# Weights by converting transfers issued ahead, and Fourier values kept as even and odd channel planes, in an eight-core two-layer trunk

## The diff under test

1. `_col_perm` orders the columns of `b_v` as the 128 even channels, then the 128 odd ones. `Bv` becomes two planes, `[2, NT, 128]`; POOL stores each group in two transfers with rows of 256 bytes (one more issue for each of 17 groups), and SP loads `f.X0` as `[64, 2, 64, 128]` in four transfers of the same size as before. The copies into `f.X0p` go; the first 128 matmuls read their stationary operand from `f.X0` with a step of 128 elements. The context part takes `CH` in place of `CHc`, with four matmuls of 256 columns in place of two, twice.
2. The `f` and `o` tiles move behind `p.W`. `G` lies over `X1` and `Y` over `M3`; SP therefore waits with the loads of `G` until the 256 matmuls of the second step are done.
3. In the fnet stage, behind the conversion of `fw`, POOL issues transfers that read f32 and write bf16: in layer 0 eight chunks of the next layer's projection matrix into `p.W`, then in each layer eight chunks of `w_out` into `o.W`. The weights stage of layer 1 goes, with its barrier, and so do the loads through `o.wst` and both multiplications of `w_out` by the gate.
4. In outp DVE multiplies each half tile by the gate out of PSUM and then adds the residual: two instructions in place of one, with a wait between them. PE takes a bank again after the multiplication.

```diff
     def pe(self, e):
         self.pe_mod(e)
         for l in range(DEPTH):
-            self.stage_end(e)
+            if l == 0:
+                self.stage_end(e)
...
+                if l > 0 and i == 0:
+                    e.wait_ge(s.w_pre.sem, s.w_pre.at(l, 8))
...
-                    e.dma_start(out=self.Bv[u:u + n, :].rearrange("(i p) c -> p i c", p=128),
-                                in_=p.BV[g % 2][:, 0:n4, :]).then_inc(sb, 16)
+                    for t in range(2):
+                        e.dma_start(out=self.Bv[t, u:u + n, :].rearrange("(i p) c -> p i c", p=128),
+                                    in_=p.BV[g % 2][:, 0:n4, t * 128:(t + 1) * 128]).then_inc(sb, 16)
...
-        for q in range(4):
-            e.dma_start(out=f.X0[:, q * 16:(q + 1) * 16, :], in_=bv[:, q * 16:(q + 1) * 16, :]).then_inc(s.ld_x.sem, 16)
+        for t in range(2):
+            bv = self.Bv[t, NC_:NT, :].rearrange("(r c) q -> r c q", c=64)
+            for q in range(2):
+                c = slice(q * 32, q * 32 + 32)
+                e.dma_start(out=f.X0[:, t, c, :], in_=bv[:, c, :]).then_inc(s.ld_x.sem, 16)
...
+        e.wait_ge(s.mm.sem, s.mm.at(l, 32 + self.nb2[l]))
         for a in range(0, TOUT[l], 4):
             b = min(a + 4, TOUT[l])
             e.dma_start(out=f.G[:, a:b, :], in_=self.Gs[a * 128:b * 128, 256:512].rearrange(
...
-        e.wait_ge(s.pd.sem, s.pd.at(l, 2))
-        e.wait_ge(s.pp.sem, s.pp.at(l, 1))
-        e.wait_ge(s.pa.sem, s.pa.at(l, 1))
+        e.wait_ge(s.ld_x.sem, s.ld_x.at(l, 4))
+        X0v = f.X0.rearrange("r t c q -> r (t c) q")
...
-                mm = e.matmul(bk[:, i * 128:(i + 1) * 128], lhsT=f.X0p[:, 4 * b + i, :], rhs=f.D1, start=True, stop=True)
+                mm = e.matmul(bk[:, i * 128:(i + 1) * 128], lhsT=X0v[:, :, 4 * b + i], rhs=f.D1, start=True, stop=True)
...
     def dve_fnet(self, e, l):
-        e.tensor_copy(out=X0pv[:, 0:32], in_=X0v[:, 0:32]).then_inc(s.pd.sem, 1)
-        e.tensor_copy(out=X0pv[:, 96:128], in_=X0v[:, 96:128]).then_inc(s.pd.sem, 1)
...
     def pool_fnet(self, e, l):
-        e.tensor_copy(out=X0pv[:, 32:64], in_=X0v[:, 32:64]).then_inc(s.pp.sem, 1)
         e.wait_ge(s.ld_w.sem, s.ld_w.at(l, 1))
         e.tensor_copy(out=f.fwb, in_=f.fwf).then_inc(s.fw.sem, 1)
+        if l + 1 < DEPTH:
+            for k in range(8):
+                e.dma_start(out=self.p.W[:, k, :], in_=self.L[l + 1]['wp'][k * 128:(k + 1) * 128, :]).then_inc(
+                    self.s.w_pre.sem, 16)
+        for k in range(8):
+            e.dma_start(out=self.o.W[k // 4][:, k % 4, :], in_=self.L[l]['wo'][k * 128:(k + 1) * 128, :]).then_inc(
+                self.s.o.ld_w.sem, 16)
...
     def pe_outp(self, e, l):
             if k == 1:
-                e.wait_ge(s.wd.sem, s.wd.at(l, 8))
-                if not last:
-                    e.wait_ge(s.wp.sem, s.wp.at(l, 8))
-                e.wait_ge(s.gb.sem, s.gb.at(l, 2 * nmod))
+                e.wait_ge(s.ld_w.sem, s.ld_w.at(l, 8))
...
                     if b >= 6:
-                        e.wait_ge(s.add.sem, s.add.at(l, b - 5))
+                        e.wait_ge(s.gx.sem, s.gx.at(l, b - 5))
...
     def dve_outp(self, e, l):
-        for k in range(8):
-            e.wait_ge(s.ld_w[k % 2].sem, s.ld_w[k % 2].at(l, k // 2 + 1))
-            e.tensor_tensor(out=o.W[0][:, k, :], in0=o.wst[k % 2], in1=o.GB[:, 0, :], op=ALU.mult).then_inc(s.wd.sem, 1)
...
-                e.tensor_tensor(out=o.xo[n % 3][:, h * 512:(h + 1) * 512], in0=ps[banks[b % 6]],
-                                in1=o.xt[n % 3][:, h * 512:(h + 1) * 512], op=ALU.add).then_inc(s.add.sem, 1)
+                e.tensor_tensor(out=o.xo[n % 3][:, c], in0=ps[banks[b % 6]], in1=o.GB[:, 1 if not last and n < 2 else 0, c],
+                                op=ALU.mult).then_inc(s.gx.sem, 1)
+                e.wait_ge(s.gx.sem, s.gx.at(l, b + 1))
+                e.tensor_tensor(out=o.xo[n % 3][:, c], in0=o.xo[n % 3][:, c], in1=o.xt[n % 3][:, c],
+                                op=ALU.add).then_inc(s.add.sem, 1)
```

More of the change, by code:

```diff
@@ L245, in sems @@
         s.m_ld = sig("m_ld", NMOD, 16)
-        s.w_ld = [sig("w_ld%d" % i, 4, 16) for i in range(2)]
-        s.w_act, s.w_pool = sig("w_act", 8), sig("w_pool", 8)
+        s.w_ld = [sig("w_ld%d" % i, [4, 0], 16) for i in range(2)]
+        s.w_pre = sig("w_pre", [0, 8], 16)
+        s.w_act, s.w_pool = sig("w_act", [8, 0]), sig("w_pool", [8, 0])
         s.p_nw = sig("p_nw", 2, 16)
@@ L319, in sems @@
         o.gcm, o.gb_mm, o.gb = sig("o_gcm", [2, 1]), sig("o_gb_mm", [4, 2]), sig("o_gb", [4, 2])
-        o.ld_w = [sig("o_ld_w%d" % i, 4, 16) for i in range(2)]
-        o.wd, o.wp = sig("o_wd", 8), sig("o_wp", [8, 0])
+        o.ld_w = sig("o_ld_w", 8, 16)
         nt = [34, NH // 128]
@@ L326, in sems @@
         o.tp, o.yt = sig("o_tp", nt), sig("o_yt", nt)
-        o.mm, o.add = sig("o_mm", [2 * k for k in nt]), sig("o_add", [2 * k for k in nt])
+        o.mm, o.gx = sig("o_mm", [2 * k for k in nt]), sig("o_gx", [2 * k for k in nt])
+        o.add = sig("o_add", [2 * k for k in nt])
     def stage_end(self, e):
@@ L1630, in sp_fnet @@
         if l < DEPTH - 1:
-            e.dma_start(out=f.Vc, in_=self.Bv[0:NC_, :].rearrange("(i p) k -> p i k", p=128)).then_inc(s.ld_c.sem, 16)
+            for t in range(2):
+                e.dma_start(out=f.Vc[:, :, t, :], in_=self.Bv[t, 0:NC_, :].rearrange("(i p) q -> p i q", p=128)).then_inc(
+                    s.ld_c.sem, 16)
             e.dma_start(out=f.DC, in_=self.fDC_d).then_inc(s.ld_c.sem, 16)
-            e.dma_start(out=f.CHc, in_=self.fCHc_d).then_inc(s.ld_c.sem, 16)
+        e.wait_ge(s.mm.sem, s.mm.at(l, 32 + self.nb2[l]))
         for a in range(0, TOUT[l], 4):
@@ L1716, in pe_fnet @@
                 bk = self.fnet_free(e, l, 82 + cc)
-                for z in range(2):
-                    mm = e.matmul(bk[:, 0:256], lhsT=f.CHc[:, z, :], rhs=X3cv[:, cc, z, :], start=(z == 0), stop=(z == 1))
+                for ch2 in range(2):
+                    for z in range(2):
+                        mm = e.matmul(bk[:, 0:256], lhsT=f.CH[:, cc * 4 + ch2 * 2 + z, :], rhs=X3cv[:, ch2, z, :],
+                                      start=(ch2 + z == 0), stop=(ch2 + z == 2))
                 mm.then_inc(s.mm.sem, 1)
@@ L1880, in dve_outp @@
             e.tensor_copy(out=o.gcol[:, :, i, :], in_=bc(self.modT[l][:, 16:24, i:i + 1], [128, 8, 128])).then_inc(s.gcm.sem, 1)
-        e.wait_ge(s.gb.sem, s.gb.at(l, 2))
-        for k in range(8):
-            e.wait_ge(s.ld_w[k % 2].sem, s.ld_w[k % 2].at(l, k // 2 + 1))
-            e.tensor_tensor(out=o.W[0][:, k, :], in0=o.wst[k % 2], in1=o.GB[:, 0, :], op=ALU.mult).then_inc(s.wd.sem, 1)
+        e.wait_ge(s.gb.sem, s.gb.at(l, 2 if last else 4))
         banks = (0, 1, 2, 3, 6, 7)
@@ L1899, in pool_outp @@
         last = l == DEPTH - 1
-        if not last:
-            e.wait_ge(s.gb.sem, s.gb.at(l, 4))
-            for k in range(8):
-                e.wait_ge(s.ld_w[k % 2].sem, s.ld_w[k % 2].at(l, k // 2 + 1))
-                e.tensor_tensor(out=o.W[1][:, k, :], in0=o.wst[k % 2], in1=o.GB[:, 1, :], op=ALU.mult).then_inc(s.wp.sem, 1)
         t0 = 2 if last else 0
@@ L1927, in _col_perm @@
         a, w = off[nm]
-        perm.extend(range(a, a + w))
+        if nm == "b_v":
+            perm.extend(a + 2 * q + t for t in range(2) for q in range(w // 2))
+        else:
+            perm.extend(range(a, a + w))
     return np.array(perm)
```

78 lines of the change are left out of this document (32 added, 46 removed).

## The program it belongs to

```python
# DEPTH = 2 layers; x is (4, 4096, 1024), ctx is (4, 256, 1024)
# each layer: adaLN-modulated RMSNorm -> one input projection (1024 x 3104)
#   -> four mixers, 256 channels each -> gate -> output projection (1024 x 1024) -> gated residual
def fourier_mix(v, w_f):                       # mixer B
    vg = v.astype(float32).reshape(b_, L, FNET_GROUPS, FNET_GW)      # 4 groups of 64 channels
    f = jnp.fft.fft2(vg, axes=(1, 3), norm='ortho').real
    return (f.reshape(b_, L, BRANCH_W) @ w_f).astype(v.dtype)
...
# x = x + gate * (mixed @ w_out), gate one value per channel, from the conditioning vector
```

## Baseline

| what | us |
|---|---|
| three runs | 2341.62, 2297.07, 2336.65 (median 2336.65) |
| the profiled execution, whole | 2280.96 |
| its span on the slowest core (core 1) | 2279.4 |
| spans of the eight cores | 2228.0 to 2279.4 |
| PE busy, share of the span | 1589.0, 70% |
| DVE, ACT, POOL busy | 1239.5, 1245.0, 846.9 |

### Its profile

The page is one execution under the profiler, slowest core; times in us unless marked ns, Lnnn a source line. Parts: engine busy times, 40 slices in busy tenths (PEclk is TensorE's granted clock), DMA queues, the critical chain, the costliest instruction groups (busy, mean ns, idle before and its releaser), DMA issues.

```text
span 2279.4 us, 44425 instructions; the slowest of 8 cores (2228.0 to 2279.4 us)
## 1 busy us (share of the span) xinstructions
PE 1589.0 (70%) x12244; PEld 886.3 (39%) x12244; DVE 1239.5 (54%) x3251; ACT 1245.0 (55%) x2625; POOL 846.9 (37%) x1144
## 2 busy tenths in 40 slices
PE   5299998996168877763837880899967277763747
PEld 1154444443134444442623340455445134432623
DVE  0156675766246767785852220467775245675732
ACT  1476676764467877674712112777756456664511
POOL 0124443445334546775031112044452223576101
PEclk9599999998578997775669995899989567775579
DMA  8523443433734444314237887233333823214167
GB/s 283 159 70 87 112 124 86 114 90 81 202 97 134 115 124 123 106 52 127 60 105 257 267 258 261 78 99 99 108 112 120 224 63 94 74 42 120 48 209 250
DMA packets 181122, 298.32 MB, mean 131 GB/s; under 512 B 27330, under 2 KB 133316, under 8 KB 175444
## 3 DMA queue, kind: packets, MB, share of 16 engines
q1 hardware_dynamic: 160324, 222.68, 33.4%
q0 software_dynamic: 20560, 72.79, 10.6%
HBM read 209.54 MB, written 85.89 MB: 130 GB/s over the span
## 4 chain that ended last, share of the span: by engine, by line
PE 43%; DMA 19%; DVE 11%; issue 10%; ACT 9%; SPq 4%; POOL 2%; DVEq 1%; POOLq 0%; ACTq 0%
PE psb L611 16%; PE psb L1856 5%; DMA work<-Ymix 5%; DMA work<-xin 4%; DMA work<-wp 4%; PE psb L1269 3%; PE psb L1339 3%; ACT work L1376 3%; PE psb L1251 2%; DMA work<-X 2%; DVE work L1460 2%; PE psb L593 2%; ACT work L666 2%; PE psb L1670 1%; DMA work<-Bv 1%
## 5 line engine op out<-in xcount | busy, mean ns | idle before, releaser
L611 PE MATMUL psb<-work 128*128 128x512 bf16 (+2 forms) x2752 | 603.6, 379 | 24.9 <-ACT work L676 24.9
L611 PEld LDWEIGHTS psb<-work 128*128 128x128 bf16 x2752 | 272.6, 99 | 333.3 <-issue 48.7
L1376 ACT ACTIVATE work<-psb 128x1024 bf16<-128x1024 f32 (+2 forms) x334 | 291.9, 901 | 49.6 <-PE psb L1251 48.1
L1251 PE MATMUL psb<-work 64*128 64x256 bf16 (+1 forms) x1324 | 132.7, 303 | 150.9 <-DMA work<-Gs 73.2
L1856 PE MATMUL psb<-work 128*128 128x512 bf16 x800 | 183.6, 384 | 0.0
L882 POOL TENSOR_TENSOR work<-work 128x384 f32<-128x384 f32 x54 | 59.5, 1102 | 328.5 <-DVE work L805 328.5
L1578 POOL TENSOR_TENSOR work<-work 128x128 bf16<-128x128 f32 x120 | 56.6, 472 | 322.1 <-ACT work L1403 322.1
L1872 ACT ACTIVATE work<-psb 128x1024 bf16<-128x1024 bf16 x50 | 51.2, 1023 | 228.9 <-PE psb L1839 228.9
L666 ACT ACTIVATE work<-psb,keep 128x128 bf16<-128x128 f32 x488 | 174.6, 445 | 2.0 <-PE psb L593 2.0
L593 PE MATMUL psb<-keep,work 128*128 128x128 f32 x544 | 79.7, 293 | 135.4 <-ACT work L658 112.0
L1893 DVE TENSOR_TENSOR work<-psb,work 128x512 f32<-128x512 f32 x100 | 69.2, 692 | 176.8 <-PE psb L1856 176.8
(11 more groups left out here) (170 smaller groups left out, 3413.8 us busy)
## 6 DMA issues: line engine op xcount, KB each, us to landing
work<-xin SPq DMA_DIRECT2D x68, 512.0 KB, 5.5
work<-X SPq DMA_DIRECT2D x50, 512.0 KB, 4.6
work<-wp SPq DMA_DIRECT2D x16, 1552.0 KB, 8.9
work<-ada_w SPq DMA_DIRECT2D x24, 1024.0 KB, 8.0
X<-work POOLq DMA_DIRECT2D x34, 512.0 KB, 6.9
work<-Aqkv SPq DMA_DIRECT2D x53, 256.0 KB, 4.7
work<-Ymix SPq DMA_DIRECT2D x50, 256.0 KB, 4.5
Gs<-work POOLq DMA_DIRECT2D x12, 1024.0 KB, 6.2
```

Source lines behind the costliest of these rows:

```text
L611: mm = e.matmul(ps[2 + m % 4][:, 0:hi - lo], lhsT=p.hT[i % 3][:, q, :], rhs=p.W[:, q, lo:hi], start=(q == 0), stop=(q == 7))
L1251: mm = e.matmul(bank[:, h, col:col + (hi - lo) * 128], lhsT=T[pslot(kt // 2)][j, 2 + hg, kt % 2 * 128:kt % 2 * 128 + 128], rhs=T[pslot(it. ...
L1376: e.activation(out=v.PT[b % NPT][:, :, 0:w], in_=self.ps4[:, i:i + 2, 0:w], func=AF.Exp).then_inc(t.ex.sem, 1)
```

## Expected

Barriers make the time a sum of stages, some only transferring, others leaving transfer engines idle. Savings of 121.9 us less costs of 3.9, 2, 11, 13 and 8 gave 84: 2280.96 to 2197, plus 16 for runs, 2213 us; range 2165 to 2290.

## Measured

| what | before | after |
|---|---|---|
| runs, us | 2341.62, 2297.07, 2336.65, 2284.83 | 2177.12, 2182.53, 2181.51, 2305.62 |
| median | 2316.86 | 2182.02 |
| span of the profiled execution, slowest core (core 1 both times) | 2279.4 | 2175.6 |
| mean span of the eight cores | 2256.5 | 2164.0 |

2213 us was forecast, with a range of 2165 to 2290. The span fell by 103.8 us on the slowest core and by 92.5 us in the mean of the eight; 84 was the sum.

What follows compares the result with a forecast made beforehand.

Steps and rivals of the forecast that it cites:

- Weights stage: Layer 1's stage of weight loading before proj, in which PE does nothing: all of its 43.8 us saved.
- Relayout: Start of fnet: the DVE copies between the landing of `X0` and PE's start go, saving 15.4 us in each layer.
- constant of 1 us a layer for `D1`: Start of fnet: PE now waits for `D1`, queued behind `X0`; 0 to 2 us per layer, 1 taken.
- Stationary operand: First fnet step: reading with a 256-byte step costs 123 in place of 108 ns per matmul, 3.9 us over both layers.
- Gates `G`: Fnet: later loads of `G`, 2.2 MB, run beside the third step and cost nothing, up to 10 us if slow.
- Stores of `Bv`: Proj: twice as many short rows delay tile loads caught behind them, 1.85 us at six long waits, 11 us.
- Ring of outp: Outp's loop of waits from tile load to DVE's last add: a second DVE instruction costs 13 us, from 0 to 17.5.
- Converting transfers late for outp: Start of outp, layer 0: at 255 GB/s `w_out`, last in POOL's queue, lands 8 us late.
- Start of outp: First outp multiplication no longer waits for weight loading and scaling: 26.8 us saved in layer 0, 20.5 in layer 1.
- conversion did not limit the transfers: Rival: converting transfers are slow and `w_out` comes late; 2285 us, chance 0.16 within 2%, or 2422 us, slower, 0.07.
- loads do overlap: Rival: strided stationary loads in fnet's first step don't overlap, costing 40 in place of 4 us; 2249 us, chance 0.07.
- small costs: Rival: outp's second DVE instruction and short rows are hidden, `w_out` is in time; 121.9 us saved, 2175 us, chance 0.08.

Runs made afterwards that it cites:

- the doubled run: Changed kernel with each of the 128 first-step fnet matmuls issued twice, operand still strided by 256 bytes: 2187.85 us; a contiguous variant took 2177.16 us.
- The run with the planes alone: Kernel before, with only `Bv` in two planes read in place and no relayout copies: 2249.27, 2251.0 and 2263.88 us, ratio 0.988 to the kernel before.

## Review

### Why the prediction was right, and where a step failed

The time lay 31 us below the forecast, inside its range, and the direction was right, as in the main was the mechanism. Step by step:

- *Weights stage, 43.8 us*: measured 43.0. PE's wait from outp into proj fell from 62.42 to 21.16 us. The forecast had looked for no stretch beyond some 15 there, so this sign was missed by 6 us.
- *Relayout, 15.4 us a layer*: right; PE begins with the landing of `D1`, 0.2 us later after the first issue than `X0` did before. The constant of 1 us a layer for `D1` was not needed.
- *Stationary operand, 3.9 us for both layers*: mis-sized. It cost 3.9 in layer 0 and 3.6 in layer 1, 7.5 together. The load had been priced at 123 ns and takes 124 in the doubled run. What the step missed is that the evictions beside it get slower, one every 1.14 us in place of 0.69 us with a gap, and that the whole step then runs at 138 ns per matmul. By the rule of the Trainium skill that was weighed there (page TensorE: Matmul & The Clock Gate, section Weight-path perf modes), which allows the fast load such a step between columns, the term would have been nothing; the median loads of 252 against 143 ns decide for the rows.
- *Gates `G`, "nothing, up to 10 us"*: **this is the step that failed**. The bytes were counted and a shared rate assumed; what came was 31 us for 2.2 MB, and 7.4 us lost in layer 0. The price lay within the bound that the step named itself, but the value taken was the lower one. DVE waiting in fnet for `G`, one of the signs by which the forecast was to fall, did appear; the forecast stood because that wait cost 7 us and not tens.
- *Stores of `Bv`, 11 us*: nothing. Landing times a little apart had been turned into time taken from other transfers. The run with the planes alone shows it, and so do the chain's long waits for a tile after the change, four in layer 0 of which these are the first and the last; 12.84 us stood for one of them before:

```profile
180.94 11.72 DMA work<-xin
...
336.55 12.52 DMA work<-xin
```

- *Ring of outp, 13 us*: 12.8 by the run without the add, to some 3 us. A round takes 1209.16 - 1199.38 = 9.78 us in place of 8.99, in these rows of SP and DVE:

```profile
1199.38 0.32 SPq L1820 DMA_DIRECT2D work<-Ymix  x1
...
1208.39 0.69 DVE L1896 TENSOR_TENSOR work<-work 128x512 f32<-128x512 f32 x1
1209.16 0.32 SPq L1820 DMA_DIRECT2D work<-Ymix  x1
```

  The added instruction takes 0.69 us, where 0.61 was estimated.
- *Converting transfers late for outp, 8 us*: not late. They ran at about 297 GB/s of source, not at 255, and landed near 1126, ahead of outp's first load at 1145.54. Late `G` itself gave them part of that room.
- *Start of outp, 26.8 and 20.5 us*: outp of layer 0 fell by 18.5 in spite of the 9.8 us of the ring, so 28.3; layer 1 by 18.7 and 3.0, so 21.7. Both a little more than said.

With the savings as forecast and the costs as measured (the 7.4 beside the strided step, so that both count) the sum is 121.9 - 7.5 - 12.8 - 7.4 = 94 us; the mean of the cores fell by 92.5. That the sum of 84 came so near is in part luck: three costs of 21 us together (the stores, the late `w_out`, the constants) didn't come, and two came 11 us above what was set for them. Of the 31 us between forecast and median, 11 come from the offset between a profiled execution and the runs: 16 were added, but the median after stands only 5 us above the profiled 2177.1. The other 20 are the span of core 1, 104 in place of 84: 10 of them in the sum of 94, and the rest in core 1's shorter proj of layer 0, within the scatter of the cores; why that core had been long there isn't settled.

Of the rivals, none came true as a whole: conversion did not limit the transfers, loads do overlap (124 and not 263 ns), and of the small costs two were absent and one came as priced. The time alone would not have ruled out the last of them: 2182 is nearer to its 2175 than to 2213. The run without the add does, since the ring did get longer.

### What to carry to other kernels

A bulk transfer moved into a stage whose transfer engines are idle is not free: list every small transfer that is issued while it is under way and ask who waits for it, because that transfer may come at the bulk's end and not at its share of the rate. Price a strided operand not by the load alone but with whatever evicts beside it. And in a loop of waits ask first which load needs to be in the ring at all: that was worth 52 us of stage time here, more than half as much as the whole change.

### What the runs showed of the hardware

- Small transfers beside large ones of the other queue: 2.2 MB of `G` in 512-byte rows took 31.07 us to issue beside the projection weights and 6.64 without them; stores of `Ymix` 26.12 against 10.36. The Trainium skill, page DMA: Bandwidth & Descriptors, section Queues, rings and completion order, says that an engine takes turns between its queues packet by packet. The trace agrees as far as it goes: from 1096 to 1126 SP's queue had more packets than POOL's, but small ones, and so 1.33 of 5.76 MB (number of packets, MB, share of 16 engines):

```profile
q0 software_dynamic: 1577, 4.40, 86.0%
q1 hardware_dynamic: 2678, 1.33, 18.8%
```

- Converting transfers of f32 to bf16 ran at about 297 GB/s of source bytes, like the plain loads of the weights stage (303); the view's rate counts the bf16 bytes and shows 165 at full engines.
- A stationary operand with 256 bytes between columns takes 124 ns per 64 x 128 matmul against 107, at a granted clock of 0.50; PSUM evictions beside it follow each other every 1.14 us without a gap, where they take 0.69 us beside a contiguous one.
- Rows of 256 bytes in place of 512 in 17 groups of stores had no effect that the stages show.
